# Nine slots for expert panels, with the first three panels of each expert double-buffered and queued ahead

## The edit

The ring has nine slots. Panels 0, 1 and 2 have two slots each, and panels 3, 4 and 5 one. SyncE now queues panels 0 to 2 of the next expert, and then panels 3 to 5 of this one. Three panels of expert 1 are loaded ahead of expert 0's last ones, where it was two, and the first of them waits for an event of the hybrid mixer. Room for the ninth slot is made by placing the sum over the experts in the memory of `hT`, and the outputs of the second pass in that of the first norm's parameters. The last norm's gain and bias, 512 KB each, now go into a panel slot, behind the last expert's panels on SyncE's queue; before, ScalarE's queue loaded them ahead of expert 0.

```diff
-XRING = 8
+XRING = 9
...
-        self.ln1 = sb("ln_params", [P, 2, D])
-        self.ln = [self.ln1, flat(k.hT[:]).rearrange("p (i n) -> p i n", i=2)]
-        self.acc = sb("moe_sum", [P, TT, D])
+        with ExitStack() as c:
+            self.ln1 = sb("ln_params", [P, 2, D], ctx=c)
+        self.y_x = [sb(f"extra_expert_out_{part}", [P, D], F32R)[:] for part in ("high", "low")]
+        self.ln = [self.ln1, k.experts[:, EXPERT_SLOTS[0][2], 0:2 * D].rearrange("p (i n) -> p i n", i=2)]
+        self.acc = flat(k.hT[:]).rearrange("p (t n) -> p t n", t=TT)
...
-        self.y_x = [sb("extra_expert_out", [P, D], F32R)[:], sb("extra_expert_out_low", [P, D], F32R)[:]]
...
-EXPERT_SLOTS = ((1, 2, 3, 4, 5, 6), (1, 2, 7, 0, 5, 6))
-DOUBLE = (2, 3)
+EXPERT_SLOTS = ((1, 2, 3, 4, 5, 6), (8, 7, 0, 4, 5, 6))
+SINGLE, DOUBLE = (3, 4, 5), (0, 1, 2)
...
-    for i, name in enumerate(("ln2_g_2", "ln2_b_2")):
-        A.dma_start(m.ln[1][:, i, :], a[name][0].partition_broadcast(P)).then_inc(s.late, 16)
...
-    def load_expert(e, odd, panels, ahead):
-
-        for j in panels:
-            if j == 4 and ahead:
-                for i in DOUBLE:
-                    expert_slot_free(e - 1, i)
-                    load(e + 1, 1 - odd, i)
-            expert_slot_free(e - (2 if j in DOUBLE else 1), j)
+    def load_rest(e, odd):
+        for j in SINGLE:
+            expert_slot_free(e - 1, j)
             load(e, odd, j)
 
-
+    def load_next(e, odd):
+        for j in DOUBLE:
+            expert_slot_free(e - 1, j)
+            load(e + 1, 1 - odd, j)
+
+    def pairs(first, end, *order):
+        with S.Fori(first, end) as pair:
+            for odd in range(2):
+                for part in order:
+                    part(pair * 2 + odd, odd)
+
+
+    S.wait_ge(s.hg_out, 2)
+    load(1, 1, 0)
     for j in range(3):
         S.wait_ge(*slot_free(k, PANELS - 4 + j))
         load(0, 0, j)
     S.wait_ge(s.nat_T, 10)
+    load(1, 1, 1)
+    S.wait_ge(*slot_free(k, PANELS - 1))
     load(1, 1, 2)
-    S.wait_ge(*slot_free(k, PANELS - 1))
-    load(1, 1, 3)
     S.wait_ge(*hybrid_done(s, 14))
     for j in range(3, 6):
         load(0, 0, j)
-    load_expert(1, 1, (0, 1, 4, 5), True)
-    with S.Fori(1, NE // 2 - 2) as pair:
-        for odd in range(2):
-            load_expert(pair * 2 + odd, odd, (0, 1, 4, 5), True)
-    load_expert(NE - 4, 0, (0, 1, 4, 5), True)
-    load_expert(NE - 3, 1, (0, 1, 4, 5), False)
-    for e in (NE - 2, NE - 1):
-        load_expert(e, e % 2, range(6), False)
+    load_next(1, 1)
+    load_rest(1, 1)
+    pairs(1, NE // 2 - 1, load_next, load_rest)
+    load_rest(NE - 2, 0)
+    load_next(NE - 2, 0)
+    load_rest(NE - 1, 1)
+    expert_slot_free(NE - 2, 2)
+    for i, name in enumerate(("ln2_g_2", "ln2_b_2")):
+        S.dma_start(m.ln[1][:, i, :], k.a[name][0].partition_broadcast(P)).then_inc(s.late, 16)
```

## The computation

```python
def moe(h, router_w, router_b, w_up, b_up, w_down, b_down):
    logits = xt @ router_w + router_b
    top_vals, top_idx = lax.top_k(logits, TOP_K)          # 4 of 32 experts
    gates = jax.nn.softmax(top_vals, axis=-1)
    ...
    def expert_block(args):
        xblk, e = args
        hcat = xblk @ w_up[e] + b_up[e]                   # 1024 -> 2048
        x_glu = jnp.minimum(hcat[:, 0::2], SWIGLU_LIMIT)
        x_lin = jnp.clip(hcat[:, 1::2], -SWIGLU_LIMIT, SWIGLU_LIMIT)
        act = x_glu * jax.nn.sigmoid(SWIGLU_ALPHA * x_glu) * (x_lin + 1.0)
        return act @ w_down[e] + b_down[e]                # 1024 -> 1024
    ...
    out = jax.ops.segment_sum(contrib, tok_sorted, num_segments=N)

h = layer_norm(DEEPNORM_ALPHA * h + moe(h, ...), ln2_g, ln2_b)
```

## The kernel as it stood

| | us |
|---|---|
| time, median of 3 runs (lowest to highest) | 1805.95 (1804.02 to 1806.44) |
| time of the profiled execution | 1803.09 |
| its span | 1801.9 |
| TensorE busy in it | 1699.2 (94%) |
| matmuls of L2216 on panels of the up product | 450.7 busy |
| the same of the down product | 233.4 busy |

### One profiled run, no edit

How to read it: one execution, slowest core, us unless ns; L and a number is a source line. 1 busy time by engine, 2 the same in 40 slices (tenths; PEclk the granted TensorE clock), 3 DMA queues, 4 the chain that set the end, 5 groups by cost and what they waited for, 6 DMA issues and landing times.

```text
span 1801.9 us, 24171 instructions
## 1 busy us (share of the span) xinstructions
PE 1699.2 (94%) x9226; PEld 1018.6 (57%) x9227; DVE 800.7 (44%) x1133; ACT 614.0 (34%) x799; POOL 43.8 (2%) x77
## 2 busy tenths in 40 slices
PE   8999999999999999999999999999999998999996
PEld 8889997788999797876333333232333223333332
DVE  7864447645544656877332232222222223222224
ACT  6755545554555456643111121111111111111112
POOL 3000001000000300000000000000000000000000
PEclk9999999999999999999999999999999999999998
DMA  9545555313555443447999999999999998999994
GB/s 316 181 153 187 190 189 177 141 48 125 181 189 188 164 154 126 141 146 300 397 427 430 428 428 427 428 430 428 428 429 428 428 418 350 428 429 429 428 428 182
DMA packets 88228, 537.23 MB, mean 298 GB/s; under 512 B 10880, under 2 KB 13032, under 8 KB 63592
## 3 DMA queue, kind: packets, MB, share of 16 engines
q1 hardware_dynamic: 82568, 533.23, 73.6%
q10 hardware_dynamic: 5600, 3.15, 0.7%
HBM read 535.31 MB, written 1.05 MB: 298 GB/s over the span
## 4 chain that ended last, share of the span: by engine, by line
PE 63%; DMA 20%; DVE 10%; ACT 4%; issue 2%; ACTq 1%; PEldq 0%; SPq 0%; DVEq 0%
PE psA L2216 24%; DMA expert_ring<-in_expert_w_up 20%; PE psA L526 13%; PE psB L498 11%; PE psB L509 4%; PE psA L509 3%; DVE w_low L461 2%; PE psA L2222 1%; PE psB L2245 1%; PE psB L382 1%; PE psA L2207 1%; PE psB L1581 1%; ACT w_high L454 1%; DVE normed L2725 1%; ACT activated_T L2518 1%
## 5 line engine op out<-in xcount | busy, mean ns | idle before, releaser
L2216 PE MATMUL psA<-expert_ring,gathered_T 128*64 128x512 f32 x1024 | 450.7, 596 | 19.7 <-DMA expert_ring<-in_expert_w_up 19.0
L2217 PE MATMUL psA<-expert_ring,gathered_T 128*64 128x512 f32 x1024 | 450.7, 596 | 0.0
L461 DVE TENSOR_TENSOR w_low<-panel_ring,w_high 128x1024 fp32r<-128x1024 f32 x244 | 296.2, 1223 | 191.0 <-ACT w_high L454 189.2
L454 ACT ACTIVATE w_high<-panel_ring 128x1024 fp32r<-128x1024 f32 x244 | 254.6, 1055 | 251.5 <-PE psA L526 104.7
L2216 PEld LDWEIGHTS psA<-expert_ring,gathered_T 128*64 128x64 f32 x1024 | 136.8, 137 | 326.3 <-issue 283.3
L2216 PE MATMUL psA<-expert_ring,activated_T 128*64 128x512 f32 x512 | 233.4, 599 | 7.1 <-DMA expert_ring<-in_expert_w_down 4.9
L2217 PE MATMUL psA<-expert_ring,activated_T 128*64 128x512 f32 x512 | 233.4, 599 | 0.0
L498 PE MATMUL psB<-hT_high,w_high 128*128 128x256 f32 x696 | 197.9, 284 | 0.0
L498 PE MATMUL psB<-hT_high,w_low 128*128 128x256 f32 x696 | 197.1, 283 | 0.0
L498 PE MATMUL psB<-hT_low,w_high 128*128 128x256 f32 x696 | 197.0, 283 | 0.0
L2724 DVE TENSOR_SCALAR normed<-psA 128x512 f32<-128x512 f32 x32 | 22.1, 692 | 374.9 <-PE psA L2217 374.9
(11 more groups left out here) (479 smaller groups left out, 2398.0 us busy)
## 6 DMA issues: line engine op xcount, KB each, us to landing
expert_ring<-in_expert_w_up SPq DMA_DIRECT2D x128, 2048.0 KB, 21.7
expert_ring<-in_expert_w_down SPq DMA_DIRECT2D x64, 2048.0 KB, 19.9
panel_ring<-in_mlp_w SPq DMA_DIRECT2D x32, 2048.0 KB, 7.9
panel_ring<-in_w_in SPq DMA_DIRECT2D x11, 2048.0 KB, 7.9
panel_ring<-in_fox_w_in SPq DMA_DIRECT2D x6, 2048.0 KB, 7.9
panel_ring<-in_lru_w_in SPq DMA_DIRECT2D x3, 2048.0 KB, 13.1
panel_ring<-in_lru_w_out SPq DMA_DIRECT2D x2, 2048.0 KB, 16.3
panel_ring<-in_fox_w_out SPq DMA_DIRECT2D x2, 2048.0 KB, 7.8
```

The source lines that it names most:

```text
L454: A.activation(part_rows(k.w[n % BUFFERS][0], view), view, ACT.Copy).then_inc(s.w_high, 1)
L461: V.tensor_tensor(w[1], view, w[0].bitcast(F32), ALU.subtract).then_inc(s.w_low, 1)
L2216: M.matmul(ps[0:SLOTS], lhsT, rhs[0], **flags)
L2217: return M.matmul(ps[SLOTS:P], lhsT, rhs[1], **flags)
```

## Forecast, written ahead of the run

Panel transfers were taken to bound the middle of the expert stage, where the order loses 2.9 us; moving the norm parameters gives back perhaps 0.4 us. The forecast was 1808.4 us (+0.14%), range 1803.5 to 1812.

## Timing with the edit

Change in run time: +0.29%.

The changed kernel takes 1812.38 us (median; 1807.87 to 1815.96) against 1806.44 us (1800.51 to 1810.06) for the kernel before in the same comparison: a ratio of 1.0029, 95% interval 1.0015 to 1.0043. It is slower by some 5 us by the ratio (5.9 us between the medians). The profiled execution took 1815.96 us, the longest of its kind, and its span is 1814.7 us; the one profiled before took 1803.09 us, which is among the short ones of that kernel, and its span is 1801.9 us.

A forecast was written before the change was run, and what follows sets the result against it.

The forecast's parts named there:

- the spare panel: Ahead of expert 0: one more panel loaded, worth 4.89 us; the binding load comes two later with it, not three.
- What limits the stage: Expert stage: loads take 29.3 us per expert against TensorE's 27.2 us; only the middle, about expert 9 to 21, can change.
- The sum for the middle: At the long expert: binding wait moves from panel 1 to panel 3, 9.77 - 6.86 = 2.9 us later.
- Nothing after the long expert: Behind the long expert's second pass: no added time, since no panel is waited for there.
- strongest rival: After the long expert: covering slack runs out some 1.4 experts sooner, adding waits; over 0.2% slower at 1811 us, chance 0.32.
- within 0.2%: Whole kernel: the case that the time changes by no more than 0.2%, chance 0.53.
- The norm parameters, 0.4 us back: Busy front: moving 1 MB of norm parameters off it gives back perhaps 0.4 us.

The follow-up runs named there:

- two profiles with the same start: Second profiles of the kernel before and the changed kernel, both rerun without edit, with the same clock dips up to expert 2; 1808.32 us (ratio 1.0005) and 1813.53 us (1.0026).
- another pair of profiles: The changed kernel with queuing ahead stopped one expert earlier (1809.41 us, ratio 1.0012), set against the first profile of the kernel before.

## Review

### Why the change made the kernel slower, and where the prediction was short

**The main cause.** The new order puts three panels of the next expert in front of the last three of this one, on SyncE's one queue. From expert 9 or so up to the one expert with over 64 tokens, which makes a second pass (the long expert), transfers are the limit: they run without a pause at 428 GB/s, six panels take 29.3 us to load, and TensorE needs 27.15 us for an expert. There TensorE is now last held at panel 3 of an expert, where it was panel 1. By the count of loads panel 3 comes three places later than panel 1 did, and two with the spare panel, the one more that nine slots take in before expert 0 starts. That is 1479.39 against 1469.58 us in two profiles with the same start, 9.81 us, of which TensorE's own work on two panels fills 6.86 us: 2.9 us are lost. Another 2.0 us are lost behind the long expert, at one wait near the end of the queue.

Two runs show that the order costs the time, and neither the ninth slot nor the moved buffers do. With eight slots and only the order changed (panels 0 and 1 doubled and queued first), the kernel took 1812.2 us against 1807.1 us (ratio 1.0028), as much as the whole change (1.0026 and 1.0029 in two comparisons). With nine slots and all the rest of the change, but panels 1 to 3 queued ahead of panels 4 and 5, it took 1805.6 us (0.9979).

**What limits the stage: right.** The prediction had 4.89 us for the load of a panel, 29.3 us for an expert's, and 27.2 us of TensorE's work; hence waits in the middle alone. The changed kernel shows the same rates (428 GB/s, 27.15 us).

**The sum for the middle: right.** 9.77 - 6.86 = 2.9 us were forecast; 2.86 us were measured between the first release of expert 0 and the first one in the second pass of the long expert, and 2.8 us in another pair of profiles.

**"Nothing after the long expert": this is the step that failed.** The prediction took it that no panel is waited for there, because before none was. In the changed kernel panel 3 of expert 29 is waited for, by 1.7 to 1.9 us, and the time from the end of the second pass to the output grew from 277.6 to 279.6 or 279.7 us in two pairs of profiles. The change carries the queuing ahead on for longer than before: panels of expert 30 now stand in front of panels 3 to 5 of expert 29, where the kernel before had stopped. With the queuing ahead stopped one expert earlier, as in the kernel before, the wait was gone and the time was 277.6 us again. It takes both, the order and its longer run: with panels 1 to 3 queued ahead just as far, there was no wait either. That the same shift of 2.9 us is what uses up the lead of the full ring there is argued by the count and not shown; if so, some 1.1 us of lead were left before (an estimate, 2.9 less the wait of 1.8 us).

The prediction had named waits behind the long expert as its strongest rival, slower at 1811 us, and gave them too little weight: 1808.4 us was forecast, +0.14%, with "within 0.2%" as the likeliest case, and +0.29% was measured, which from its 1805.95 us is 1811.2 us, the rival's time. So the forecast change of 2.5 us was half of the 5.2 us between the two profiles with the same start: 2.9 us in the middle, 2.2 us from the second pass on (2.0 us of it behind the second pass) and 0.1 us ahead of expert 0's first release.

**The norm parameters, 0.4 us back: no gain shows.** They are gone from the busy front: in 855 to 865 us the queues moved 79 GB/s, where it was 187 GB/s in the profile with the same start. Of these 1.08 MB, 0.54 MB are norm parameters on ScalarE's queue, and the rest are panels, which came later then. But TensorE's busy time in that stretch is 8.75 us in both, and the first release of a panel of expert 0 came at 864.45 and 864.55 us: the transfers end earlier and then wait for TensorE to release a slot. At the end of SyncE's queue the two loads cost nothing that shows, either: with them there, two other orders took 277.6 us from the second pass to the output, as the kernel before did. The Trainium skill (page "DMA: Bandwidth & Descriptors", section "Issuing engines are not separate DMA queues") says that transfers run on the same 16 DMA engines whichever engine starts them, so the move from ScalarE's queue to SyncE's would change when they run and not what they cost. The traces agree: the 1 MB left one stretch, and the rate in the middle stayed at 428 GB/s.

**The spare panel: right, and spent.** It is loaded in time that the DMA queues had to spare (in the two profiles with the same start they stood all but idle in 860 to 864 us), and puts every load one place further forward. By the count, the shift is two loads with it and three without it (14.7 us); the 9.81 us measured are two. With panels 1 to 3 queued ahead, where the last panel that TensorE is held at is panel 0, the same slot gave a kernel that is faster than before.

### What to carry to other kernels

In this kernel, where one queue didn't run dry through the whole middle, a slot that is tied to a panel bought a lead only for that panel. What counted is how many loads stand in front of the one that the consumer is last held at, against the work which the consumer has between the old place and the new one. The sum of its waits can fall while the kernel gets slower: TensorE's waits for panels were 23.9 us in all in the first profile before and 20.8 us in the first one after. And where the profile shows no wait, ask how much lead is left there before calling a shift free, above all where the change moves the end of the queue's order.

### What the runs showed of the hardware

A wait in one piece of about 2.0 us was at times followed by TensorE's slower clock: five times between 1100 and 1460 us in each profile of the changed kernel and in that of the kernel with the queuing ahead stopped earlier. The waits of up to 1.25 us in both profiles of the kernel before were not. In the kernel with panels 1 to 3 queued ahead one wait of 1.43 us was. Windows of the changed kernel's second profile (length, TensorE's busy us, granted clock, DMA share, GB/s), and the matmuls behind the wait:

```profile
1150.00:1155.00 5.00, 4.35 (x22) 1.00 0.99 423
1155.00:1160.00 5.00, 3.68 (x11) 0.70 0.99 419
```

```profile
1156.32 0.64 PE L2217 MATMUL psA<-expert_ring,gathered_T 128*64 128x512 f32 x1 [1.98 <-DMA expert_ring<-in_expert_w_up]
...
1158.29 1.06 PE L2217 MATMUL psA<-expert_ring,gathered_T 128*64 128x512 f32 x1
1159.14 1.06 PE L2217 MATMUL psA<-expert_ring,gathered_T 128*64 128x512 f32 x1
...
1160.64 0.59 PE L2217 MATMUL psA<-expert_ring,gathered_T 128*64 128x512 f32 x1
1161.08 0.59 PE L2217 MATMUL psA<-expert_ring,gathered_T 128*64 128x512 f32 x1
...
1185.70 0.64 PE L2217 MATMUL psA<-expert_ring,gathered_T 128*64 128x512 f32 x1 [0.28 <-DMA expert_ring<-in_expert_w_up]
```

Matmuls follow each other at 0.85 us instead of 0.43 us, half the rate, so the clock is at 1.2 GHz of 2.4; the granted clock of the window is 0.70. From 1160.64 us on they follow at the full rate again. The Trainium skill (page "TensorE: Matmul & The Clock Gate", Part 1) has these two states, and says that activity releases the throttle. The rows agree: the full rate came back while matmuls ran without a gap.

The drop cost no time here: the next wait is 0.28 us and not 1.98 us, since TensorE is held until the panel lands, at 1185.70 us, whatever its clock. These drops account for the lower mean clock of the changed kernel (0.983 to 0.987 against 0.987 to 0.993), which alone would suggest a cause that isn't one: in 1060 to 1460 us the granted clock is 0.98 against 1.00, which over the whole span is some 0.004, the difference between the two profiles (0.984 and 0.988).

Dips between 845 and 915 us, where TensorE waits for no panel, do cost time: the release of expert 1 came 30.8 us behind that of expert 0 with a dip between them, and 28.9 us without one, in the two profiles of the kernel before. They came in other places from one profile to the next, and the first release of expert 0 was at 860.5 us in one of these two and at 864.5 us in the other.
